# The split of three mixers' outputs moves from a block of its own into the retention's block

### What is the reference?

```python
for l in range(DEPTH):                       # DEPTH = 2
    u = rms_norm(h, norm_pre_mix[l])
    p = (u @ w_in[l]).astype(jnp.float32)
    p_ret, p_hgrn, p_ml, p_rw = split_cols(p, GROUP_COLS)
    o_ret = retention_group(p_ret)           # rotary q, k; chunks of 128; 8 heads of 64
    o_hgrn = hgrn2_group(p_hgrn, ...)
    o_ml = mlstm_group(p_ml, ...)
    o_rw, v_first = rwkv7_group(p_rw, ...)
    mixed = jnp.concatenate([o_ret, o_hgrn, o_ml, o_rw], axis=-1).astype(h.dtype) @ w_out[l]
    h = h + rms_norm(mixed, norm_post_mix[l])
    ...

def retention_group(p):
    q, k, v, g = split_cols(p, RET_SPLIT)
    qh = rotary(to_heads(q), pos)
    kh = rotary(to_heads(k), pos) * HEAD_DIM ** -0.5
    o = chunked_retention(qh, kh, to_heads(v))
    return head_rms(from_heads(o)) * jax.nn.silu(g)
```

### Which lines change?

The block of the split is dropped. Its three copies on ACT (the high parts) stand first in ACT's part of the retention's block, and its three subtractions on DVE (the low parts) first in DVE's part. TensorE waits for the third low part after its rotation products and the transposes of the values, ahead of the first woven piece. The work of every engine is the same as before.

```diff
-def split_stage(core, src, x0):
-    nc = core.nc
-    high = core.sig("x_high")
-    quarters = range(0, src.shape[1], 4)
-    with nc.Block() as block:
-        @block.scalar
-        def _(act):
-            for n in quarters:
-                nc.scalar.activation(core.x_hi[:, x0 + n:x0 + n + 4, :], src[:, n:n + 4, :], ACT.Copy).then_inc(*high.up())
-
-        @block.vector
-        def _(dve):
-            for q, n in enumerate(quarters):
-                dve.wait_ge(*high.at(q + 1))
-                nc.vector.tensor_tensor(core.x_lo[:, x0 + n:x0 + n + 4, :], src[:, n:n + 4, :],
-                                        core.x_hi[:, x0 + n:x0 + n + 4, :].bitcast(F32), ALU.subtract)
-    core.end()
...
-def retention_stage(m, p, weave):
+def retention_stage(m, p, mixed, weave):
+    high, low = m.sig("x_high"), m.sig("x_low")
+    parts = [slice(4 + n, 8 + n) for n in range(0, 12, 4)]
...
             transpose_values(pe, m, v, 4).then_inc(*v_turned.up())
+            pe.wait_ge(*low.at(3))
             weave.pe(pe, 0)
...
         @block.scalar
         def _(act):
+            for n, at in enumerate(parts):
+                nc.scalar.activation(m.x_hi[:, at, :], mixed[:, 4 * n:4 * n + 4, :], ACT.Copy).then_inc(*high.up())
             nc.scalar.activation(g, g, ACT.Silu)
...
         @block.vector
         def _(dve):
+            for n, at in enumerate(parts):
+                dve.wait_ge(*high.at(n + 1))
+                nc.vector.tensor_tensor(m.x_lo[:, at, :], mixed[:, 4 * n:4 * n + 4, :], m.x_hi[:, at, :].bitcast(F32), ALU.subtract)\
+                    .then_inc(*low.up())
             dve.wait_ge(*rotated.at(1))
...
-        split_stage(m, m.a(MIX_AT + 4, 12), 4)
...
-        retention_stage(m, there, out_rest)
+        retention_stage(m, there, m.a(MIX_AT + 4, 12), out_rest)
```

### Where does the old version spend its time?

The page is one execution under the profiler, slowest core; times in us unless marked ns, Lnnn a source line. Parts: engine busy times, 40 slices in busy tenths (PEclk is TensorE's granted clock), DMA queues, the critical chain, the costliest instruction groups (busy, mean ns, idle before and its releaser), DMA issues. The chain is left out here.

```text
span 4066.6 us, 60691 instructions
## 1 busy us (share of the span) xinstructions
PE 3704.1 (91%) x25784; PEld 3283.8 (81%) x25784; DVE 2027.0 (50%) x1993; ACT 1745.7 (43%) x1704; POOL 1699.5 (42%) x672
## 2 busy tenths in 40 slices
PE   8898888899999999897898799999998889889988
PEld 7787777788888887787788688888887778878877
DVE  5546533555555555646632555555555433254464
ACT  4425433544444444415443544444445334444434
POOL 0425556399990000325655399995000144440000
PEclk9998899999999999998999899999999999999999
DMA  5423334477775553423334477775554533335543
GB/s 190 139 63 110 116 114 161 159 238 243 238 238 176 186 186 125 137 68 102 117 120 145 158 237 240 240 238 185 183 187 165 166 107 115 104 106 187 176 155 124
DMA packets 378825, 655.46 MB, mean 161 GB/s; under 512 B 13712, under 2 KB 189920, under 8 KB 377744
## 3 DMA queue, kind: packets, MB, share of 16 engines
q1 hardware_dynamic: 363248, 596.98, 44.9%
q0 software_dynamic: 15392, 55.79, 4.0%
HBM read 645.37 MB, written 6.29 MB: 160 GB/s over the span
## 5 line engine op out<-in xcount | busy, mean ns | idle before, releaser
L213 PE MATMUL ps<-x_parts,w_hi 128*128 128x512 f32 x6160 | 2193.0, 400 | 93.7 <-DVE x_parts L1242 24.8
L184 ACT ACTIVATE w_hi<-weight_ring 128x2048 fp32r<-128x2048 f32 (+1 forms) x564 | 1065.8, 1890 | 1625.4 <-PE ps L214 1112.7
L214 PE MATMUL ps<-x_parts,w_lo 128*128 128x256 f32 x6160 | 1736.5, 282 | 0.0
L213 PEld LDWEIGHTS ps<-x_parts,w_hi 128*128 128x128 f32 x6160 | 1168.9, 190 | 387.4 <-issue 70.2
L192 DVE TENSOR_TENSOR w_lo<-weight_ring,w_hi 128x2048 fp32r<-128x2048 f32 x392 | 952.6, 2430 | 1049.3 <-ACT w_hi L184 1049.2
L192 POOL TENSOR_TENSOR w_lo<-weight_ring,w_hi 128x2048 fp32r<-128x2048 f32 (+1 forms) x172 | 793.8, 4619 | 1342.0 <-ACT w_hi L184 1335.0
L214 PEld LDWEIGHTS ps<-x_parts,w_lo 128*128 128x128 f32 x6160 | 1175.3, 191 | 0.0
L557 PE MATMUL ps<-x_parts,w_hi 128*128 128x256 f32 x2592 | 790.8, 305 | 120.4 <-POOL w_lo L192 82.9
L558 PE MATMUL ps<-x_parts,w_hi 128*128 128x256 f32 x2592 | 754.4, 291 | 0.0
L559 PE MATMUL ps<-x_parts,w_lo 128*128 128x256 f32 x2592 | 753.1, 291 | 0.0
L557 PEld LDWEIGHTS ps<-x_parts,w_hi 128*128 128x128 f32 x2592 | 518.5, 200 | 154.9 <-POOL w_lo L192 85.3
(11 more groups left out here) (396 smaller groups left out, 2560.7 us busy)
## 6 DMA issues: line engine op xcount, KB each, us to landing
weight_ring<-in_w_in SPq DMA_DIRECT2D x212, 1024.0 KB, 5.2
weight_ring<-in_w_ffn_gate SPq DMA_DIRECT2D x88, 1024.0 KB, 5.3
weight_ring<-in_w_ffn_up SPq DMA_DIRECT2D x88, 1024.0 KB, 5.2
weight_ring<-in_w_ffn_down SPq DMA_DIRECT2D x88, 1024.0 KB, 5.3
spare<-in_w_ada POOLq DMA_DIRECT2D x96, 512.0 KB, 4.7
weight_ring<-in_w_out SPq DMA_DIRECT2D x32, 768.0 KB, 4.5
weight_ring<-in_w_out SPq DMA_DIRECT2D x24, 1024.0 KB, 5.1
weight_ring<-in_w_br_a SPq DMA_DIRECT2D x8, 1024.0 KB, 5.1
```

Of the source, the lines that this page charges most:

```text
L184: core.nc.scalar.activation(core.w_hi[:, g % 2, at], core.ring[:, (self.start + g) % RING, at], ACT.Copy)\
L213: mm(out, hi, core.x_parts[:, x, :, :].rearrange("p a t -> p (a t)"), start=first, stop=False)
L214: return mm(out[:, 0:T], lo, core.x_hi[:, x, :], start=False, stop=last)
```

### How fast was the old version?

| what | value |
|---|---|
| median of 3 runs | 4072.08 us (4067.03 to 4074.83) |
| the profiled execution, its own time | 4068.5 us |
| its span in the trace | 4066.6 us |
| mean granted clock of TensorE | 0.959 of full speed |
| busy: PE, DVE, ACT, POOL | 91%, 50%, 43%, 42% of the span |
| DMA, mean | 161 GB/s |

### What was predicted before the run?

The prediction took TensorE to bound the kernel around the change, idle during the split. 4.85 us plus 0.5 us in each of two layers, 10.7 us, took 4072.1 to 4061.4, rounded to 4061.5 us; range 4056 to 4067.

### Faster or slower?

Run time stayed within half a per cent, down by 0.35%.

The changed kernel took 4059.3 us (median of 8 runs, 4050.06 to 4066.37), the kernel before beside it 4073.11 us (8 runs, 4066.95 to 4080.67). The ratio is 0.9965, 95% interval 0.9952 to 0.9978: 14.3 us less (9.0 to 19.6), or 13.8 us by the medians. The prediction said 4061.5 us.

A forecast was written before the change was run, and what follows sets the result against it.

The forecast's parts named there:

- The block's start, 4.85 us sooner in each layer: Retention's block begins at about 605.3 us instead of 610.15, so rotation products and tables' transfer start some 4.85 us sooner.
- The split stays off the path: Retention's block: low parts end about 4.6 us after its start, while VectorE waits for the tables until 6.9 us.
- ScalarE in time for the transposed values: Retention's block: ScalarE's copies and Silu done after about 5.3 us, in time for the values TensorE turns.
- The rotation products at the full clock in 3.5 us: Start of the retention's block: without idle time, TensorE's rotation products take an estimated 3.5 us, not 5.72 us.
- Only 0.5 us of that counted: Before the first decayed product: values and second slab come about 1 us earlier, but tables hold the queries; 0.5 us counted.
- What follows keeps the gain: After the retention's start: a chain of TensorE work that should keep the forecast gain of 10.7 us.
- The way to the other side: Retention: GpSimd's earlier low part and VectorE's rotary products delay queries and second slab beyond the block's cost; 4077 us, slower 0.03.
- the forecast's premise: At the first decayed product: it waits for VectorE's rotated queries, which the tables hold, so only 0.5 us counts.
- The sum: Both layers: 4.85 + 0.5 = 5.35 us in each, 10.7 us in all.

### Why was the prediction right in its direction and short in one term?

The main cause: before the change TensorE stood idle for 5.59 us in each layer, while ScalarE and VectorE made the split, and then began its rotation products at the lower clock. Now it works during the split. The stretch from the split's first copy to the retention's first decayed product fell from 25.17 and 25.43 us to 18.84 and 18.83 us, 12.9 us in two layers, and the time fell by 14.3 us (9.0 to 19.6). With the split inside the retention's block but TensorE made to wait for it, only 1.3 us of these 12.9 were left, and the time's ratio was 0.9992 (0.9981 to 1.0002).

- *The block's start, 4.85 us sooner in each layer: held.* The idle time of TensorE fell from 5.59 to 0.73 us, by 4.86 us.
- *The split stays off the path: held, but for TensorE with nothing to spare.* VectorE waited another 2.56 us for the tables, as forecast. TensorE needs the split as well, behind its transposes, and that was not worked out: the split's last low part ended at 615.61 us, the transposes at 615.59 us. That the two came out level was luck.
- *ScalarE in time for the transposed values: missed by a little.* Silu ended about 5.3 us after the block's start, as forecast, but with the faster rotation the transposes ended 4.6 us after it, so the copy of the values began at 616.24 us, 0.65 us behind them.
- *The rotation products at the full clock in 3.5 us: held.* They took 3.67 us at a granted clock of 1.00, that is 2.4 GHz; before, their first 2.4 us ran at 0.50, 1.2 GHz, behind 5.59 us of idle time. With useless products in the old block to fill that time they took 3.67 us as well; with TensorE idle for 5.34 us in the new block, 5.85 and 6.15 us.
- *Only 0.5 us of that counted in each layer, since the tables of the rotary embedding hold the queries: this step failed.* Beyond the 4.86 us the stretch lost 1.47 us in the first layer and 1.74 us in the second. The tables arrived as late after their issue as before: VectorE's first rotary product began 7.18 and 6.68 us after it, before 6.93 and 6.67 us. But they were not the limit. With the old block and a busy TensorE they came no sooner after their issue either (6.97 and 8.21 us), and still the stretch fell by 2.06 and 2.24 us. With their transfer held back in the changed kernel, so that VectorE began its rotary products 5.0 us later against the split in the first layer and 6.2 us in the second, the stretch grew by 0.26 and 1.03 us only. What holds the queries is the order in which VectorE's rotary products and GpSimd's low parts of the weights pass each other, as told below.
- *What follows keeps the gain: held.* The stretch between the two layers' retentions and the one to the end changed by 1.1 and 0.5 us.
- *The way to the other side, the two engines in each other's way: it is there, but did not outweigh the gain.* VectorE's second rotary product became shorter in the first layer (3.83 us for 5.52) and longer in the second (4.33 us for 2.29), where TensorE's wait for GpSimd became shorter (2.00 us for 3.61).

These are the rows of the kernel before on which that reading rests, first VectorE and GpSimd in the first layer, then both and TensorE in the second, and a window behind TensorE's wait there, with the granted clock of 0.50 (POOL L192 makes the low parts of the weights, DVE L1439 and L1440 are the second and third rotary products, PE L557 begins the second slab, PE L1350 is the first decayed product):

```profile
619.28 8.97 POOL L192 TENSOR_TENSOR w_lo<-weight_ring,w_hi 128x1536 fp32r<-128x1536 f32 x2 [15.35 <-ACT w_hi L184]
619.38 5.52 DVE L1439 TENSOR_TENSOR h<-h,arena 128x2048 f32<-128x2048 f32 x1
624.93 5.47 DVE L1440 TENSOR_TENSOR h<-h,arena 128x2048 f32<-128x2048 f32 x1
...
2161.83 2.29 DVE L1439 TENSOR_TENSOR h<-h,arena 128x2048 f32<-128x2048 f32 x1
2162.05 10.86 POOL L192 TENSOR_TENSOR w_lo<-weight_ring,w_hi 128x1536 fp32r<-128x1536 f32 x2 [15.40 <-ACT w_hi L184]
2167.45 0.58 PE L557 MATMUL ps<-x_parts,w_hi 128*128 128x256 f32 x1 [3.61 <-POOL w_lo L192]
2173.42 0.70 PE L1350 MATMUL ps<-h 64*128 64x256 f32 x4
```

```profile
2167.45:2170.70 3.25, 3.25 (x15) 3.25 (x16) 2.10 (x1) 0.00 (x0) 3.25 (x1) 0.50 0.59 178
```

And of the kernel after in the second layer:

```profile
2155.25 4.33 DVE L1429 TENSOR_TENSOR h<-h,arena 128x2048 f32<-128x2048 f32 x1
2157.49 0.39 PE L557 MATMUL ps<-x_parts,w_hi 128*128 128x256 f32 x1 [2.00 <-POOL w_lo L192]
```

In the first layer the copy of the transposed values began 1.45 us earlier after the block's start (5.22 instead of 6.67 us), and GpSimd's low parts with it. GpSimd began its first one 0.54 us behind the start of VectorE's first rotary product, no longer 2.23 us behind it. That first product reads PSUM and takes 2.29 us all the same, and the second one, which has to wait for the low part, takes 1.69 us less. With the 0.25 us taken off by which the tables came later after their issue, that is about the 1.47 us.

In the second layer the forecast's premise did not hold. Before the change the queries were ready at 2169.56 us, and the first decayed product stood at 2173.42 us behind TensorE's own woven pieces, with no wait for VectorE. There GpSimd had stood behind VectorE's second product, TensorE had waited 3.61 us for its second slab of woven weights (those of the output product, whose pieces it runs between the retention's steps), and the pieces behind that wait ran at a granted clock of 0.50 for 3.25 us. Now it waits 2.00 us, and the queries come last there too, as in the first layer.

The sum was thus short by about 1.1 us a layer, 2.2 us in all: 12.9 us in the trace for 10.7 forecast. How the 12.9 us divide is not fully additive: the clock gives 4.3 us of them where the old block stays, and there ScalarE had Silu done in time; the remaining 8.6 us are 4.3 us a layer, not 4.85.

One thing stays open. VectorE's first rotary product waits for two transfers together: 256 KB of cosines and sines, which it reads, and 1536 KB of the decay table, which it does not. In the first layer of the changed kernel they landed 2.9 and 6.3 us after their issue. No run lets the product begin at the first of them, so it is not shown what earlier queries would be worth.

On the clock, the Trainium skill, in "TensorE: Matmul & The Clock Gate", Part 1, section "What's actually happening", says that an idle TensorE falls to 1.2 GHz and a busy one is given 2.4 GHz. The trace agrees: 0.50 behind 5.59 us of idle time, 1.00 behind 0.73 us. Waits between these went either way: soon after one of 2.00 us the changed kernel was at 0.50 in both layers, after one of 1.73 us the kernel before stayed at 1.00 in its first.

### What carries over to other kernels?

A short stage in which the busiest engine had nothing to do cost nearly its own length here and, in the clock, part of what came next; look at the granted clock of the first window behind each such gap. Work of other engines is best put beside that engine's work that does not depend on it, with the wait at the first instruction that does: here the same edit with the wait a few instructions earlier gave almost nothing. A transfer that ends a wait in the trace need not be the limit: see first whether the work behind it runs at its own length, and in every place where the change acts, as the two layers here were limited by different engines before the change.

### What did the runs show of the hardware?

In these traces VectorE's products of two SBUF tensors and GpSimd's subtractions do not overlap; each waits for the other's whole instruction. In the changed kernel a product of 2.29 us by itself took 3.83 us where one low part of about 3.5 us had begun at 618.70 us: it ended at 624.32 us, some 2.1 us behind the end of that low part. The next, again behind a low part, took 5.46 us. GpSimd waits likewise: in the kernel before, two low parts whose first was begun 0.22 us behind the start of such a product took 10.86 us, and 6.90 us in the kernel with late tables, where almost nothing stood in their way. So two instructions that are each queued behind the other alternate, and the length of one in the trace contains its wait. The product that reads PSUM and one SBUF tensor ran beside a low part at its usual 2.29 us. The Trainium skill, in "SBUF — State Buffer", section "Who interferes with whom", says that a VectorE instruction with two SBUF inputs contends with a GpSimd instruction that reads SBUF, that the port pair they share is an exclusive lock, and that a VectorE instruction with at most one SBUF input does not contend outside the modes that use both ports. The trace agrees, at 3.83 and 5.46 us for the first two and 2.29 us for the third.
